# Banded mask on VectorE, norm transposes by DMA, and memory attention on the unnormalised rows, in a fused encoder block on 8 cores

## The edit

- For blocks 9 to 31, the mask of the two (at an end, one) side key blocks is no longer added by 128-column matmuls of the identity with the mask; VectorE adds it to the scores in PSUM before its maxima.
- For blocks 8 to 31, the rows of both norms (memory and channel mixer) are transposed by DMA from SBUF to SBUF, not by TensorE with a copy out. The gain of the channel mixer's norm is then multiplied in place by VectorE.
- Memory attention, for all blocks: `x` is cast without the norm's factor; the factor is the scale of the exponential and of the negated maximum.
- The tables of places are new; in the last window the second half of the down products runs block by block, and the final norm follows each block.
- Some start-up semaphores are merged.

```diff
+    FT = (-1, -1, -1, 1)
+    LASTDN = (55, 57, 60, 63)
-    KD = dict(out=0, r1=1, sq=2, var=3, xn=4, tr=4, cp=5, sc=6, mx=7, ex=9, nm=9, pt=10, pc=None, mo=15, r2=16)
+    KD = dict(out=0, r1=1, xn=2, sq=5, var=6, tr=3, cp=5, sc=6, mx=7, ex=9, nm=9, pt=10, pc=None, mo=15, r2=16)
+    WN, FSQ, FVR, FXN, FEV = (45, 53, 54, 60), (-4, -8, -6, -4), (-4, -3, -2, -3), (-2, -2, -1, -3), (1, 1, 1, 1)
-    AD = dict(sc=(2, 3, 5, 6), ex=(3, 4, 6, 7), dx=8, nm=8, pt=9, pc=None, pv=14, po=14, ld=15)
+    AD = dict(sc=(2, 3, 4, 6), ex=(3, 4, 5, 7), dx=8, nm=8, pt=9, pc=None, pv=14, po=14, ld=15)
-    NSTEP = 51
+    NSTEP = 52
...
# TensorE
-                pe.matmul(bk[:, 0:w1]..., q, qkv[:, 0:len(kb), k0:k0 + P], start=True, stop=False)
-                side = [(s_, k) for s_, k in kb if k != 1]
+                i = pe.matmul(bk[:, 0:w1]..., q, qkv[:, 0:len(kb), k0:k0 + P], start=True, stop=alone)
+                side = [] if alone else [(s_, k) for s_, k in kb if k != 1]
...
-            if k == K["tr"]:
+            if k == K["tr"] and n < NMP:
                 m_trans(n)
...
-                    if k == 0:
+                    if k == 0 and n < NMP:
                         f_trans(n)
...
# ScalarE
+            if k == K["xn"]:
+                wact.wait_ge(o_add, 2 * n + 2)
...
+                act.copy(xn, xr[n % NXR]).then_inc(m_xn, 1)
...
-            if k == K["xn"]:
-                wact.wait_ge(m_pow, n + 1)
-                scaled(n, st_m, m_xn)
...
-            if k == K["cp"]:
+            if k == K["cp"] and n < NMP:
...
                 act.copy(hTm, b16(at["mt", n], KC)).then_inc(m_hT, 1)
...
-                               scale=1.0 / 16, accum_out=ms[:, 4 + h:5 + h]).then_inc(m_exp, 1)
+                               scale=st_m[n % 2][:, 2:3], accum_out=ms[:, 4 + h:5 + h]).then_inc(m_exp, 1)
...
# VectorE
+            if n >= NLP:
+                side, m0 = sides(n)
+                for h2 in range(2):
+                    sc = at["sc", n, pp, h2][:, 0:384].rearrange("p (a b) -> p a b", b=P)[:, side, :]
+                    m = mask[:, m0:m0 + P * sc.shape[1]].rearrange("p (a b) -> p a b", b=P)
+                    dve.tensor_tensor(sc, sc, m, ALU.add).then_inc(s_max, 1)
+                wdve.wait_ge(s_max, maxima(n, pp) - 1)
...
-            dve.tensor_tensor(hTf[:, :, t * P:(t + 1) * P], b16(at["ft", n], KC), gain(24), ALU.mult).then_inc(f_hT, 1)
+            h = hTf[:, :, t * P:(t + 1) * P]
...
+                wdve.wait_ge(d_fx, 16 * (n - NMP + 1))
+                src = h
+            dve.tensor_tensor(h, src, gain(24), ALU.mult).then_inc(f_hT, 1)
...
-        down_evict(NG - 1, 1, 2, 4)
-        for t in range(5):
-            if t < 4:
-                variance(st_z[t % 2], z_sq, NB - 4 + t, z_var)
-            if t > 0:
-                z_scaled(NB - 4 + t - 1)
+        for t in range(4):
+            down_evict(NG - 1, 1, t, t + 1)
+            variance(st_z[t % 2], z_sq, NB - 4 + t, z_var)
+            z_scaled(NB - 4 + t)
...
# the queue of SyncE
+        def x_turn(n):
+            wsp.wait_ge(m_xn, n + 1)
+            wsp.wait_ge(m_sc, 2 * n)
+            sp.dma_start_transpose(out=hTm, in_=xn).then_inc(d_mx, 16)
+
+        def f_turn(n):
+            g, t = divmod(n, 4)
+            wsp.wait_ge(f_xn, n + 1)
+            wsp.wait_ge(f_gu, 44 * g)
+            sp.dma_start_transpose(out=hTf[:, :, t * P:(t + 1) * P], in_=xn).then_inc(d_fx, 16)
```

More of the change, by code:

```diff
@@ L203, in build_program @@
     hTm = view(193.625, BF16, KC, P)
-    junk = view(193.625, BF16, D)
     junk_steps = view(80, BF16, D)
@@ L207, in build_program @@
     PmT = view(197.625, BF16, KC, P)
-    d_wdw, d_idn, d_mask, d_vec, d_gfin, d_bin, d_bdw = (
-        sem(n) for n in ("d_wdw", "d_idn", "d_mask", "d_vec", "d_gfin", "d_bin", "d_bdw"))
+    d_wdw, d_mask, d_vec, d_bin, d_bdw = (
+        sem(n) for n in ("d_wdw", "d_mask", "d_vec", "d_bin", "d_bdw"))
     d_win = [sem("d_win%d" % k) for k in range(KC // 2)]
@@ L263, in blocks, with sides, maxima, hT_there @@
         return [((n + k - 1) % 3, k) for k in range(3) if 0 <= n + k - 1 < NB]
+    def sides(n):
+        if n == NB - 1:
+            return slice(0, 1), 0
+        return (slice(1, 3), slice(0, 3, 2), slice(0, 2))[n % 3], (P, 0, P)[n % 3]
+    def maxima(n, pp):
+        return 4 * n + pp + 1 if n < NLP else 4 * NLP + 12 * (n - NLP) + 3 * pp + 3
+    def hT_there(n):
+        return (m_hT, n + 1) if n < NMP else (d_mx, 16 * (n - NMP + 1))
     def tr_of(n):
@@ L328, in unit_done @@
         return f_dn, 8 * w + 4 * u + 4
+    FT = (-1, -1, -1, 1)
     NLP = 9
     NMP = 8
+    LASTDN = (55, 57, 60, 63)
     at = {}
-    KW = dict(out=0, r1=1, sq=2, var=3, xn=4, tr=4, cp=5, sc=6, mx=7, ex=9, nm=9, pt=11, pc=11, mo=13, r2=14)
-    KD = dict(out=0, r1=1, sq=2, var=3, xn=4, tr=4, cp=5, sc=6, mx=7, ex=9, nm=9, pt=10, pc=None, mo=15, r2=16)
-    KS = dict(out=0, r1=1, sq=2, var=3, xn=4, tr=6, cp=7, sc=10, mx=11, ex=12, nm=13, pt=15, pc=16, mo=20, r2=21,
-              fsq=22, fvr=23, fxn=24, ftr=25, fev=26)
+    KW = dict(out=0, r1=1, xn=2, sq=5, var=6, tr=4, cp=5, sc=6, mx=7, ex=9, nm=9, pt=11, pc=11, mo=13, r2=14)
+    KD = dict(out=0, r1=1, xn=2, sq=5, var=6, tr=3, cp=5, sc=6, mx=7, ex=9, nm=9, pt=10, pc=None, mo=15, r2=16)
+    KS = dict(out=0, r1=0, xn=4, sq=3, var=4, tr=6, cp=7, sc=10, mx=11, ex=12, nm=13, pt=15, pc=16, mo=20, r2=21, fsq=22, fvr=22, fxn=24, ftr=25, fev=26)
     AC = dict(sc=(0, 2, 4, 6), ex=(1, 3, 5, 7), dx=8, nm=9, pt=13, pc=13, pv=17, po=18, ld=18)
     AP = dict(sc=(0, 2, 4, 6), ex=(1, 3, 5, 7), dx=8, nm=9, pt=13, pc=13, pv=21, po=22, ld=22)
+    WN, FSQ, FVR, FXN, FEV = (45, 53, 54, 60), (-4, -8, -6, -4), (-4, -3, -2, -3), (-2, -2, -1, -3), (1, 1, 1, 1)
+    XW, LT, LG = (8, 21, 34, 50), (35, 38), (35, 36, 39, 40)
+    WS0, W0 = (-8, 8, 24, 40), (0, 8, 23, 40)
     AW = dict(sc=(2, 3, 5, 6), ex=(3, 4, 6, 7), dx=8, nm=8, pt=10, pc=10, pv=12, po=12, ld=13)
-    AD = dict(sc=(2, 3, 5, 6), ex=(3, 4, 6, 7), dx=8, nm=8, pt=9, pc=None, pv=14, po=14, ld=15)
-    NSTEP = 51
+    AD = dict(sc=(2, 3, 4, 6), ex=(3, 4, 5, 7), dx=8, nm=8, pt=9, pc=None, pv=14, po=14, ld=15)
+    AS = dict(sc=(2, 3, 5, 6), ex=(3, 4, 6, 7), dx=7, nm=8, pt=10, pc=10, pv=13, po=13, ld=13)
+    NSTEP = 52
+    S0 = (0, 8, 16, 24)
+    SA = ((3, -2), (4, 11), (5, 27))
+    SN = 47
+    L1 = dict(st=(4, 8, 12, 16), nm=(6, 10, 14, 18), tr=(22, 26), gt=(23, 24, 27, 28))
+    XB = (5, 13, 21, 40)
     def conv_att(s_):
@@ L354, in step_first @@
     def step_first(s_):
-        return [(n, s_ - 8 * n) for n in range(4) if 0 <= s_ - 8 * n <= 26]
+        return [(n, s_ - S0[n]) for n in range(4) if 0 <= s_ - S0[n] <= KS["fev"]]
     def step_next(s_):
-        return [(4, s_ - NSTEP + 4)] if s_ >= NSTEP - 4 else []
+        return [(4, s_ - SN)] if s_ >= SN else []
     def step_att(s_):
-        return [(n, s_ - s0) for n, s0 in ((3, -2), (4, 14), (5, 30)) if s_ >= s0]
+        return [(n, s_ - s0) for n, s0 in SA if s_ >= s0]
     def win_tiles(w, hb):
@@ L365, in win_tiles @@
             return []
-        return [(4 * w + 4 + t, hb - s0) for t, s0 in enumerate((-8 if w > 0 else -4, 8, 24, 40)) if hb >= s0] + (
-            [(4 * w + 8, hb - 58)] if hb >= 58 else [])
+        return [(4 * w + 4 + t, hb - s0) for t, s0 in enumerate(WS0 if w > 0 else (-5,) + W0[1:]) if hb >= s0] + (
+            [(4 * w + 8, hb - 66 - WS0[0])] if hb >= 66 + WS0[0] else [])
     def win_chain(w, hb):
@@ L377, in win_norm @@
             return []
-        return [(4 * w + 4 + t, hb - s0) for t, s0 in enumerate((45, 51, 54, 60))]
+        return [(4 * w + 4 + t, hb - s0) for t, s0 in enumerate(WN)]
     def pe_program():
@@ L397, in a_trans @@
             wpe.wait_ge(a_hT, n - 1)
-            wpe.wait_ge(d_idn, 16)
+            wpe.wait_ge(d_mask, 48)
             pst = b16(bank[n % 2], KC)
@@ L464, in scores @@
                 wpe.wait_ge(d_qkv[s_], 16 * (m // 3 + 1))
-            wpe.wait_ge(d_mask, 32)
+            wpe.wait_ge(d_mask, 48)
+            alone = n >= NLP
             for h2 in range(2):
@@ L470, in scores @@
                 k0 = 512 + h2 * P
-                pe.matmul(bk[:, 0:w1].rearrange("p (a b) -> p a b", b=P), q, qkv[:, 0:len(kb), k0:k0 + P], start=True, stop=False)
-                side = [(s_, k) for s_, k in kb if k != 1]
+                i = pe.matmul(bk[:, 0:w1].rearrange("p (a b) -> p a b", b=P), q, qkv[:, 0:len(kb), k0:k0 + P], start=True, stop=alone)
+                side = [] if alone else [(s_, k) for s_, k in kb if k != 1]
                 for s_, k in side:
-                    i = pe.matmul(bk[:, s_ * P:(s_ + 1) * P], ident[:], mask[:, k * P:(k + 1) * P], start=False, stop=(s_, k) == side[-1])
+                    i = pe.matmul(bk[:, s_ * P:(s_ + 1) * P], ident[:], mask[:, (k // 2) * P:(k // 2 + 1) * P], start=False, stop=(s_, k) == side[-1])
             i.then_inc(s_sc, 1)
@@ L540, in m_scores @@
         def m_scores(n, u):
-            wpe.wait_ge(m_hT, n + 1)
```

(141 more changed lines are left out.)

8 lines of the change are left out of this document (2 added, 6 removed).

## The computation

```python
u = rms_norm(x, g_mix) @ w_in + b_in              # GLU value | gate | q | k | v
y_conv = silu(layer_norm(depthwise_conv31(a * sigmoid(gate)) + b_dw))
# attention: 8 query heads, 2 key heads, 128-query blocks against 3 key blocks,
s = where(|i - j| <= 128, q k / 8, -inf)          # banded mask
p = softmax with a sink logit;  y_attn = p @ v
x = x + concat(y_conv, y_attn) @ w_out + b_out
# memory cross-attention, 4 heads of 256
h = rms_norm(x, g_mem_q)
x = x + softmax((h @ w_q) km / 16) vm @ w_o       # km, vm from rms_norm(mem)
# channel mixer, 2816 wide
h = rms_norm(x, g_ffn)
x = x + (silu(h @ w_gate) * (h @ w_up)) @ w_down
out = rms_norm(x, g_final)
```

## Where the time went without the edit

| | |
|---|---|
| time before, median of 3 runs | 1943.75 us (1943.04 to 1946.14) |
| the profiled execution's own time, and its span | 1942.43 us, 1941.1 us |
| spans of the 8 cores in it | 1925.9 to 1941.1 us |
| TensorE busy (matmul) | 1791.9 us, 92% |
| VectorE, ScalarE, GpSimd busy | 1117.3, 743.7, 117.4 us |
| DMA transposes (`p_turn`, `m_turn`): issued in the windows, median from issue to landing | 47, 4.7 us |
| end of the last matmul, and of the last VectorE operation | 1929.2 us, 1938.1 us |

### Profiler output for the unedited kernel

The page is one execution under the profiler, slowest core; times in us unless marked ns, Lnnn a source line. Parts: engine busy times, 40 slices in busy tenths (PEclk is TensorE's granted clock), DMA queues, the critical chain, the costliest instruction groups (busy, mean ns, idle before and its releaser), DMA issues.

```text
span 1941.1 us, 31028 instructions; the slowest of 8 cores (1925.9 to 1941.1 us)
## 1 busy us (share of the span) xinstructions
PE 1791.9 (92%) x10128; PEld 913.0 (47%) x10128; DVE 1117.3 (58%) x2439; ACT 743.7 (38%) x1612; POOL 117.4 (6%) x210
## 2 busy tenths in 40 slices
PE   6999997766689999999999999999999999999997
PEld 4555556633344544444444444444444444444443
DVE  6666655565546646664766566556646664664432
ACT  7454541235533543443434333342333343432210
POOL 2000100000000000000000000000000000000000
PEclk9999995588889999999999999999999999999999
DMA  9668654783028978534644474447446534644542
GB/s 198 156 183 196 176 149 140 264 209 134 6 36 213 194 163 252 162 109 130 217 141 127 134 216 147 125 121 237 109 129 206 154 109 130 191 133 126 191 147 103
DMA packets 175451, 303.92 MB, mean 157 GB/s; under 512 B 104294, under 2 KB 138648, under 8 KB 155959
## 3 DMA queue, kind: packets, MB, share of 16 engines
q1 hardware_dynamic: 169839, 268.86, 44.8%
q0 software_dynamic: 4736, 31.86, 9.9%
q10 hardware_dynamic: 720, 1.23, 0.2%
HBM read 254.77 MB, written 65.10 MB: 165 GB/s over the span
## 4 chain that ended last, share of the span: by engine, by line
PE 74%; DMA 7%; DVE 7%; issue 5%; ACT 4%; SPq 2%; POOL 1%; DVEq 0%; ACTq 0%; POOLq 0%
PE pair L683 14%; PE pair L667 11%; PE pair L656 11%; PE pair L408 10%; PE pair L545 5%; PE pair L562 5%; PE pair L523 2%; PE pair L525 2%; PE pair L471 2%; PE pair L501 2%; PE pair L531 2%; DMA arena<-x 2%; DMA out<-arena 2%; DVE small L1068 2%; ACT arena L836 1%
## 5 line engine op out<-in xcount | busy, mean ns | idle before, releaser
L667 PE MATMUL pair<-arena 128*128 128x512 bf16 x1408 | 336.5, 382 | 0.0
L656 PE MATMUL pair<-arena 128*128 128x512 bf16 x1408 | 333.0, 379 | 1.6 <-DVE arena L1159 1.6
L683 PE MATMUL pair<-arena 128*128 128x512 bf16 x1408 | 321.8, 379 | 0.0
L1068 DVE TENSOR_REDUCE small<-pair 128x1 f32<-128x384 f32 (+1 forms) x256 | 128.5, 544 | 180.2 <-PE pair L474 179.9
L830 ACT ACTIVATE arena<-arena 128x1024 bf16<-128x1024 f32 x87 | 92.0, 1058 | 362.9 <-DVE arena L1118 340.9
L1118 DVE TENSOR_TENSOR arena<-pair,arena 128x512 f32<-128x512 f32 x192 | 128.4, 688 | 174.1 <-PE pair L525 69.0
L794 ACT ACTIVATE arena<-pair,small 128x384 bf16<-128x384 f32 (+1 forms) x256 | 144.7, 570 | 206.0 <-DVE small L1072 205.7
L408 PE MATMUL pair<-arena 128*128 128x512 bf16 (+1 forms) x1024 | 216.2, 356 | 0.0
L909 ACT ACTIVATE arena<-pair 128x512 f32<-128x512 f32 x176 | 104.8, 595 | 286.1 <-PE pair L656 241.1
L656 PEld LDWEIGHTS pair<-arena 128*128 128x128 bf16 x1408 | 136.5, 98 | 160.7 <-issue 2.3
L667 PEld LDWEIGHTS pair<-arena 128*128 128x128 bf16 x1408 | 136.0, 98 | 153.8 <-issue 3.9
(11 more groups left out here) (115 smaller groups left out, 2003.5 us busy)
## 6 DMA issues: line engine op xcount, KB each, us to landing
arena<-s_gu SPq DMA_DIRECT2D x77, 1024.0 KB, 5.2
arena<-x SPq DMA_DIRECT2D x64, 512.0 KB, 7.2
arena<-s_wd SPq DMA_DIRECT2D x28, 1024.0 KB, 4.9
out<-arena SPq DMA_DIRECT2D x32, 512.0 KB, 6.2
arena<-w_gate_up POOLq DMA_DIRECT2D x11, 1024.0 KB, 12.2
s_gu<-arena SPq DMA_DIRECT2D x11, 1024.0 KB, 11.7
arena<-s_wd SPq DMA_DIRECT2D x14, 768.0 KB, 4.2
s_y<-arena SPq DMA_DIRECT2D x4, 2058.0 KB
```

Source lines behind the costliest of these rows:

```text
L656: i = pe.matmul(bank[2 * (c % 2)][:], w4[:, 0, k, (c % 2) * P:(c % 2 + 1) * P], hTf[:, k, :], start=(k == 0), stop=(k == KC - 1))
L667: i = pe.matmul(bank[2 * (c % 2) + 1][:], w4[:, 1, k, (c % 2) * P:(c % 2 + 1) * P], hTf[:, k, :], start=(k == 0), stop=(k == KC - 1))
L683: i = pe.matmul(bank[t][:], actT[:, c, t * P:(t + 1) * P], w3[:, c - c0, :], start=(c == 0), stop=(c == NFC - 1))
L1068: i = dve.tensor_reduce(a[:, 0, hh:hh + 1], at["sc", n, pp, h2][:, 0:w1], AX.X, ALU.max)
```

## Forecast, written ahead of the run

The prediction took TensorE to bound the windows. From 1943.75 us it took 60 us (42 small matmuls, 13 removed wait, 5 tail) and added 20 us of new waits: 1904 us, range 1880 to 1930 us.

## Measured

Run time went down by 2.9%.

The kernel after takes 1889.11 us (median of 4 runs, 1886.17 to 1894.8) beside 1944.95 us for the kernel before in the same runs. The ratio is 0.9711, 95% interval 0.9679 to 0.9744: faster by 55.8 us, where 40 us were forecast. The profiled run of after is the longest of its four (span 1893.7 us, on core 7; cores 1876.5 to 1893.7 us); the one of before spanned 1941.1 us on core 3. In some executions the cores of one die have a lower granted clock and take longer (0.929 to 0.939 on cores 0 to 3 of one profiled execution, 0.960 to 0.963 on its other four); such cores and executions are left out of the times given here. A window runs from its first gate matmul to that of the next, the fourth stage from the first output projection to the first gate matmul.

A forecast was written before the change was run, and what follows sets the result against it.

The forecast's parts named there:

- TensorE sets the time of the windows: In the windows: TensorE is busy 163.86 and 164.58 of 170 us, so TensorE work taken out should shorten them.
- 744 small matmuls at 56 ns: Mostly in the windows: 360 mask matmuls and 384 transposes taken off TensorE, 56 ns each, save about 42 us.
- new waits: TensorE waiting for PSUM banks held longer by VectorE's adds and for DMA transposes: 20 us lost, under 1 us per block.
- The removed wait: TensorE's 17.5 us idle before norm transposes, waiting for ScalarE: about three quarters, 13 us, belongs to blocks from 8 on.
- The tail: After the last matmul: with last products block by block, only one block's final norm remains behind, some 5 us less.

## Looking back

### Why the prediction was right, and where its sum was not

The direction and the range were right (1904 us forecast, 1880 to 1930; 1889.11 us measured). **The main cause is that the norm rows of blocks 8 to 31 are transposed by DMA and no longer by TensorE.** With the mask and these transposes both put back on TensorE, at the new places, the kernel took 1923.15 us and its windows (0 to 6, mean of the cores, here and below) 1249.3 us; with the mask alone put back, so with the transposes by DMA, 1891.7 us and 1217.3 us. Between these two runs only the transposes moved (and their place, by a half step): 31.5 us of time, 32.0 us of windows. The mask on VectorE gave 1.1 us of windows on top. With the transposes alone put back and the adds left on VectorE the kernel took 1941.55 us, 0.9977 of before. What was left of the gain with both put back, about 21 us by the medians (1923.15 against 1944.32 us for the kernel before beside it), comes from the new places, the cast of x itself and the tail, less what the start lost.

- *TensorE sets the time of the windows.* Right: TensorE's busy time in them fell by 39.9 us (1219.4 to 1179.5), its idle time stayed (36.1 to 36.7), and they got 39.3 us shorter.
- *744 small matmuls at 56 ns are worth 42 us.* Right as busy time: 20.5 us went with the transposes and 16.5 us with the mask. The Trainium skill, page "TensorE: Matmul & The Clock Gate", section "Wait — 56ns, not 53.3ns?", has 55.6 ns from start to start of 128-column matmuls on the warm array; the trace agrees (24 transposes in 1.34 us at a granted clock of 1.00). But the 360 mask matmuls bought next to nothing: as they went, TensorE's idle time rose by 15.3 us (21.4 to 36.7), through VectorE's adds (62 us more work in these windows). In the waits, mean of the cores, 8.5 us of this are the down products' wait for VectorE's product, absent with the mask on TensorE, and 6.7 us the scores' wait for banks (16.0 to 22.7). The forecast's sum had nearly this, as 20 us for the mask matmuls and 20 us for new waits.
- *The removed wait is worth 13 us, new waits cost 20 us.* The net, 7 us of more idle time, was measured as 0.6, in three steps: the new places and the cast of x itself took 3.3 us off (36.1 to 32.8), the DMA transposes 11.4 us (32.8 to 21.4), and the adds gave 15.3 us back. The sizes are near, that of the removed wait in part by luck. It stood for the transposes' wait for the rows that ScalarE writes, 17.5 us before; 384 of the 456 transposes in that reading are of blocks from 8 on, so its share was 14.7 us, not 13. With the transposes back on TensorE at the new places this wait was 0.0 us in the windows of one core, so it was not the DMA that removed it. What the DMA removed were waits of the matmuls that come after the transposes: mostly of the scores for the next of the four PSUM banks, and of the memory scores for the copied rows. Idle transposes put in as mere work cost 15.1 us of the 32.0 us; the other 17 us were these waits, of the banks and the copies together, which no run separates. Places unfit for transposes on TensorE are not a likely reason: the kernel before, with its own places, needs 1255.5 us for the windows, more than 1249.3. The new waits came mostly from the adds: TensorE's waits for DMA in the windows are 3.7 us (1.3 before), mean of the cores.
- *The tail gives 5 us.* It gave 2.8 (10.2 to 7.4 us after the last matmul, mean of the cores). The forecast took the chain's last piece of TensorE, which ended 7.6 us ahead of the last multiplication, for the last matmul; that ended later, 5.9 us ahead of it, and after has 3.2 us there: the last block's square, factor and multiplication still follow each other.
- *Left out: everything before the windows.* This is the step that failed, a missing term. The stage that brings the first four blocks up to the channel mixer fell from 128.8 to 112.0 us. With its old places put back it took 131.3 us; with the norm's factor put back on the rows, 112.4 us. So its gain is the new places (among them attention of blocks 4 and 5 three steps earlier, the residual add moved up, one step more), not the memory attention on x itself; which of these places does it was not separated. Against it, the first projection matmul starts 4.9 us later, by the trace through a merged start-up semaphore: the first transposes now wait for three loads, the identity, the mask and the broadcast output bias. No run put the separate semaphores back.

The timeline of TensorE in before, at the start, on its slowest core (start us, us, engine, line, what, idle before and its releaser):

```profile
38.08 3.19 PE L391 MATMUL pair<-arena 128*128 128x256 bf16 x24 [0.94 <-ACT arena L759]
42.64 1.05 PE L401 MATMUL pair<-ident,arena 128*128 128x128 bf16 x16 [1.37 <-ACT arena L759]
```

The same in after, on its slowest core:

```profile
38.02 3.18 PE L419 MATMUL pair<-arena 128*128 128x256 bf16 x24 [0.93 <-ACT arena L796]
47.35 1.86 PE L429 MATMUL pair<-ident,arena 128*128 128x128 bf16 x16 [6.15 <-DMA bout<-b_out]
```

The transposes begin 4.7 us later, behind the load of a bias that they do not read. The sum with the measured terms: 39.3 + 0.3 of windows, 2.8 of tail, 16.8 of fourth stage, less 4.9 of start-up and 2.6 between, is 51.7 us on the mean core of the two profiled executions. Their slowest cores differ by 47.4 us (1941.1 and 1893.7), the medians of all executions by 55.8 us; the profiled one of after was the longest of four. The forecast gain of 40 us was 15.8 us short of this; 9.3 us is what the stages before the windows net on the mean core, and the forecast had no term for them.

### What to carry to other kernels

Price a transpose on TensorE that takes a PSUM bank of a short rotation twice: by its own time, and by the waits that its bank and the copy out of it put on the matmuls behind it; here the two were about equal (15 and 17 us). Work taken off the busiest engine pays only if the engine that gets it does not sit between that engine and its buffers: VectorE's adds did and gave nearly all of it back (15.3 of 16.5 us), the DMA transposes did not. When a change rewrites all tables of places, give each stage outside the main loop a term of its own, also when it is zero, and look at what a merged semaphore newly waits for.

### What was not expected of the hardware and the kernel

- The two moves do not add up. With the transposes still on TensorE, moving the mask to VectorE makes the windows longer by about 17 us (1249.3 to 1266.4 us, the latter on four cores; idle time 32.8 to 63.0), and the scores' wait for the exponentials grows from 12.1 to 30.0 us, mean of the cores; with the transposes on DMA it changes the windows by 1 us.
- The multiplication by the channel mixer's gain is no faster from SBUF than it was from PSUM: 1226 ns and 1222 ns for 128x1024, bf16 rows by a broadcast f32 gain. The Trainium skill, page "VectorE: DVE Perf Modes", section "The perf-mode tier table (the rule you actually need)", gives tensor_tensor twice the rate on bf16 in SBUF; it is not reached here, where one of the operands is f32; no run tries a bf16 gain.
- Doubling the DMA transposes did not slow the old ones. By kind, median from issue to landing over all cores, those of the banded probabilities (128x3072) took 5.7 us before and after and those of the memory probabilities (128x1024) 3.1 us before and after, while the DMA engines' mean busy share in a window rose from 0.51 to 0.59. The new ones (128x1024) took 3.1 us for the memory norm and 4.9 us for the channel mixer's. The 4.7 us for all 47 of before and the 3.8 us for all 95 of after are medians over different mixes.
